# Computing every second gate product of two ConvFFNs as a split product

## The edit

The gate products of odd units (11 of 22 in each ConvFFN) become split products. Their slabs join the list of slabs to be cut. VectorE adds high and low into a buffer g_sum, and GpSimd multiplies that by r into the input of the taps, which VectorE did before.

```diff
+def split_gate(key):
+    return key[0] == "g" and key[2] % 2 == 1
+SPLIT_PRODUCTS = [key for key in ORDER if key[0] in SPLIT_KINDS or split_gate(key)]
...
 # TensorE
-                    product(("g", l, j), main(NORM_AT[norm]), T - NORM_AT[norm],
+                    if split_gate(("g", l, j)):
+                        split_product(("g", l, j), x_split, x16)
+                    else:
+                        product(("g", l, j), main(NORM_AT[norm]), T - NORM_AT[norm],
...
 # ScalarE
                 for j in range(FF):
                     q = UNIT0[l] + j
+                    if split_gate(("g", l, j)):
+                        split_highs("g", l, j)
+                        read_low("g", l, j, scale=1 / W_SCALE)
                     tap0(q, cst("conv_f_w", 3 * (FF * l + j)), begin("up", l, j))
                     read_low("up", l, j)
                     act.wait_ge(conv_done, q + 1)
...
 # GpSimd
+                    if split_gate(("g", l, j)):
+                        pool.wait_ge(evacuated, emptied("g", l, j))
+                        o, own = begin("g", l, j), g_sum[:, j // 2 % 2, :]
+                        nc.gpsimd.tensor_tensor(cin(q)[:, 2 + o:2 + SEG_A], own[:, o:SEG_A],
+                                                r_rows[:, frames(o)][:, 0:SEG_A - o], ALU.mult).then_inc(g_scaled, 1)
+                        nc.gpsimd.tensor_tensor(cin(q)[:, C_B:CIN], own[:, SEG_A:T], r_rows[:, frames(SEG_A)],
+                                                ALU.mult).then_inc(g_scaled, 1)
                     pool.wait_ge(silu_done, FF * l + j + 1)
...
 # VectorE
+                    if split_gate(("g", l, j)):
+                        high, low = read_split("g", l, j)
+                        gates = FF // 2 * l + j // 2
+                        if gates >= 2:
+                            dve.wait_ge(g_scaled, 2 * (gates - 1))
+                        dve.scalar_tensor_tensor(g_sum[:, j // 2 % 2, o:T], high, 1 / W_SCALE, low, ALU.mult,
+                                                 ALU.add).then_inc(evacuated, 1)
+                        split_lows("g", l, j)
                         split_lows("up", l, j)
+                        dve.wait_ge(g_scaled, 2 * (gates + 1))
+                        gap3(q, cst("state_f", 2 * at, 2))
+                    else:
...
                     taps_and_factor(q, lambda k: cst("conv_f_w", 3 * at + k), H_SCALE, "up", l, j)
                     if j:
                         hidden_half(l, j - 1)
```

More of the change, by code:

```diff
@@ L126 @@
 F16_MAX = 65504.0
-SPLIT_PRODUCTS = [key for key in ORDER if key[0] in SPLIT_KINDS]
+def split_gate(key):
+    return key[0] == "g" and key[2] % 2 == 1
+SPLIT_PRODUCTS = [key for key in ORDER if key[0] in SPLIT_KINDS or split_gate(key)]
 SPLIT_SLABS = sorted({t // 8 for key in SPLIT_PRODUCTS
@@ L178 @@
 Y_DVE, Y_TILES = 6, 3
-_READS = np.cumsum([2 if key[0] == "g" else 1 for key in ORDER])
+_READS = np.cumsum([2 if key[0] == "g" and not split_gate(key) else 1 for key in ORDER])
 def begin(*key):
@@ L249, in build @@
         x16 = sbuf("x16", KD * T, F16)[:].rearrange("p (m n) -> p m n", m=KD)
+        g_sum = sbuf("g_sum", 2 * T)[:].rearrange("p (i n) -> p i n", i=2)
         low_sum = sbuf("low_sum", 2 * T)[:].rearrange("p (i n) -> p i n", i=2)
@@ L339, in build @@
         gap_ready = sem("gap_ready")
+        g_scaled = sem("g_scaled")
         first_tap = sem("first_tap")
@@ L559, in ffn @@
                 for j in range(FF):
-                    product(("g", l, j), main(NORM_AT[norm]), T - NORM_AT[norm],
-                            (lambda k: pe.wait_ge(xg_ready, KD * norm + k + 1)) if j == 0 else None)
+                    if split_gate(("g", l, j)):
+                        split_product(("g", l, j), x_split, x16)
+                    else:
+                        product(("g", l, j), main(NORM_AT[norm]), T - NORM_AT[norm],
+                                (lambda k: pe.wait_ge(xg_ready, KD * norm + k + 1)) if j == 0 else None)
                     if j == 1:
@@ L1204, in ffn @@
                     unit_free(q)
-                    out = read("g", l, j)
                     o = begin("g", l, j)
[L1207 to L1211, removed]
-                    at = FF * l + j
-                    gap3(q, cst("state_f", 2 * at, 2))
-                    if j:
-                        split_lows("up", l, j)
+                    at = FF * l + j
+                    if split_gate(("g", l, j)):
[6 more added lines that the diff above has]
+                        split_lows("g", l, j)
+                        split_lows("up", l, j)
+                        dve.wait_ge(g_scaled, 2 * (gates + 1))
+                        gap3(q, cst("state_f", 2 * at, 2))
+                    else:
+                        out = read("g", l, j)
+                        dve.tensor_tensor(cin(q)[:, 2 + o:2 + SEG_A], out[:, 0:SEG_A - o], r[:, o:SEG_A],
+                                          ALU.mult).then_inc(evacuated, 1)
+                        dve.tensor_tensor(cin(q)[:, C_B:CIN], out[:, SEG_A - o:T - o], r[:, SEG_A:T],
+                                          ALU.mult).then_inc(evacuated, 1)
+                        dve.wait_ge(evacuated, emptied("g", l, j) - 1)
+                        gap3(q, cst("state_f", 2 * at, 2))
+                        if j:
+                            split_lows("up", l, j)
                     taps_and_factor(q, lambda k: cst("conv_f_w", 3 * at + k), H_SCALE, "up", l, j)
```

## The program it belongs to

```python
def conv_ffn(h, past_f, w_up, conv_w, w_down):
    z = h @ w_up
    g, up = jnp.split(z, 2, axis=-1)
    gc, new_past_f = causal_dwconv(g, past_f, conv_w)      # 3 taps along the frames
    return (jax.nn.silu(gc) * up) @ w_down, new_past_f
```

## Where the time went without the edit

| what | value |
|---|---|
| time, median of 3 runs | 393.32 us (392.74 to 393.9) |
| span of the profiled execution, slowest core (6) | 421.0 us, granted TensorE clock 0.840 |
| span of core 0 in it | 400.9 us, granted clock 0.910 |
| busy share on core 6: PE, DVE, ACT, POOL | 94%, 71%, 52%, 38% |
| one unit of the first ConvFFN on core 0 (clock 1.00) | 3.45 us, idle time of DVE ahead of the gate 0.39 us |
| one unit of the second ConvFFN on core 0 (clock 0.81) | 3.93 us, idle time of DVE ahead of the gate 0.98 us |

### One profiled run, no edit

How to read it: one execution, slowest core, us unless ns; L and a number is a source line. 1 busy time by engine, 2 the same in 40 slices (tenths; PEclk the granted TensorE clock), 3 DMA queues, 4 the chain that set the end, 5 groups by cost and what they waited for, 6 DMA issues and landing times.

```text
span 421.0 us, 8960 instructions; the slowest of 8 cores (400.9 to 421.0 us)
## 1 busy us (share of the span) xinstructions
PE 394.2 (94%) x3138; PEld 372.7 (89%) x3138; DVE 298.7 (71%) x748; ACT 219.8 (52%) x482; POOL 158.6 (38%) x353
## 2 busy tenths in 40 slices
PE   6999985999999999999999999799999999999980
PEld 5994574999999999989999999799999999989980
DVE  1399999464867677688895887255877677787851
ACT  3324540574654555568885551463655555576720
POOL 1259877053632322341623455243522322330111
PEclk9988875788888888889999999888888888888885
DMA  8999892467898988999999999787877877895004
GB/s 214 337 299 358 294 325 53 129 216 222 246 266 251 274 261 253 272 268 316 332 334 240 304 313 323 197 261 241 297 248 258 293 260 252 273 269 210 1 2 52
DMA packets 30956, 103.27 MB, mean 245 GB/s; under 512 B 4576, under 2 KB 6240, under 8 KB 30816
## 3 DMA queue, kind: packets, MB, share of 16 engines
q1 hardware_dynamic: 28736, 100.56, 77.0%
q10 hardware_dynamic: 2176, 2.15, 2.4%
HBM read 101.85 MB, written 0.84 MB: 244 GB/s over the span
## 4 chain that ended last, share of the span: by engine, by line
PE 74%; DVE 10%; issue 4%; POOL 4%; DMA 3%; ACT 2%; SPq 1%; ACTq 0%; DVEq 0%; POOLq 0%
PE psum L406 34%; PE psum L426 26%; PE psum L435 13%; DVE conv L1002 4%; DMA hv<-xv_in 3%; DVE conv L999 1%; DVE w_lo L1155 1%; POOL conv L815 1%; POOL a_in L826 1%; POOL hidden L889 1%; PE psum L456 1%; SPq L377 1%; DVE v_rows L1068 0%; SPq L366 0%; PE psum L529 0%
## 5 line engine op out<-in xcount | busy, mean ns | idle before, releaser
L406 PE MATMUL psum<-xg,ring 128*128 128x138 f32 (+3 forms) x1024 | 157.0, 315 | 2.4 <-DMA ring<-slabs 1.5
L406 PEld LDWEIGHTS psum<-xg,ring 128*128 128x128 f32 x1024 | 146.4, 216 | 4.7 <-DMA ring<-slabs 2.0
L1155 DVE SCALAR_TENSOR_TENSOR w_lo<-ring,w_hi 128x1024 f16<-128x1024 f32 x104 | 127.5, 1245 | 0.0
L649 ACT ACTIVATE w_hi<-ring 128x1024 fp32r<-128x1024 f32 x104 | 107.5, 1046 | 5.5 <-PE psum L426 3.0
L426 PE MATMUL psum<-x_split,w_hi 128*128 128x272 f32 (+1 forms) x480 | 80.9, 316 | 0.0
L426 PEld LDWEIGHTS psum<-x_split,w_hi 128*128 128x128 f32 x480 | 69.4, 211 | 0.0
L426 PE MATMUL psum<-hidden,w_hi 128*128 128x272 f32 (+1 forms) x352 | 61.7, 316 | 1.8 <-POOL hidden L889 1.8
L879 POOL TENSOR_TENSOR result<-silu,factor 128x104 f32<-128x104 f32 (+1 forms) x44 | 19.1, 435 | 114.0 <-ACT silu L738 105.6
L426 PEld LDWEIGHTS psum<-hidden,w_hi 128*128 128x128 f32 x352 | 51.0, 208 | 2.3 <-POOL hidden L889 2.3
L685 ACT ACTIVATE conv_out<-conv_in,const 128x136 f32<-128x136 f32 (+1 forms) x52 | 21.2, 408 | 46.4 <-DVE conv_in L1107 46.4
L435 PE MATMUL psum<-x,w_lo 128*128 128x136 f16 (+1 forms) x480 | 42.9, 238 | 0.0
(11 more groups left out here) (109 smaller groups left out, 460.4 us busy)
## 6 DMA issues: line engine op xcount, KB each, us to landing
ring<-slabs SPq DMA_DIRECT2D x188, 512.0 KB, 5.8
mix_w<-mix ACTq DMA_DIRECT2D x1, 828.0 KB, 12.6
hv<-xv_in SPq DMA_DIRECT2D x1, 768.0 KB, 11.8
x_all<-x_in SPq DMA_DIRECT2D x4, 168.0 KB, 6.9
y<-xg SPq DMA_DIRECT2D x2, 201.0 KB, 5.5
ln_v_rows<-lnv ACTq DMA_DIRECT2D x1, 384.0 KB, 8.5
bias_s<-bs ACTq DMA_DIRECT2D x1, 276.0 KB, 13.9
const<-consts ACTq DMA_DIRECT2D x1, 258.0 KB, 6.4
```

The source lines that it names most:

```text
L406: last = nc.tensor.matmul(psum[:, bank(*key), 0:n], tile(FIRST_TILE[key] + k), rhs(k), start=k == 0, stop=k == ks - 1)
L649: nc.scalar.activation(w_hi[:, s % SPLIT_DEPTH, :], slab(n), ACT.Copy, scale=W_SCALE).then_inc(w_hi_ready, 1)
L1155: dve.scalar_tensor_tensor(w_lo[:, i, :], slab(SPLIT_SLABS[s]), W_SCALE, w_hi[:, i, :].bitcast(F32), ALU.mult, ALU.subtract).then_inc(w_lo ...
```

## Expected

The prediction took a closed loop between VectorE and ScalarE to bound the ConvFFNs: 11 x 1.9 plus 11 x 2.9, about 53 us more, less some 5 us from a better clock; it gave 440 us, range 420 to 456 us.

## On the chip

The kernel now needs 22.1% more time.

The changed kernel takes 481.48 us (median of 4 runs, 477.88 to 490.69) against 393.03 us of the kernel before. The ratio is 1.221, with a 95% interval of 1.2145 to 1.2275.

The account below looks back on a forecast made before the run.

Parts of the forecast that it names:

- TensorE's saving counts for nothing: In both ConvFFNs the change takes about 0.4 us from TensorE per split gate, at most some 9 us, without setting the pace.
- The ring: Odd ConvFFN units: VectorE and ScalarE wait on each other, some 7 us whatever TensorE does; about 9.8 us per pair.
- The base of the second ConvFFN: Second ConvFFN before the change: 7.86 us per pair, so about 9.8 us after adds 11 x 1.9 us.
- A better clock gives 5 us back: TensorE, waiting for low parts, may keep a better clock behind the ConvFFNs' closed loop and give some 5 us back.
- GpSimd's two products cost nothing: In the split gates' row scaling, GpSimd's two products lie beneath VectorE's low parts and add no time.
- The way to the other side: ScalarE's copies run far enough ahead, TensorE keeps the lead, 9 us come off: about 385 us; chance of faster 0.07.

## Review

### Why the prediction was right about the mechanism and wrong about the size

**Main cause.** In an odd unit VectorE and ScalarE wait for each other in a ring that TensorE has no part in. After the last tap of the even unit ScalarE makes SiLU, two high parts of weight slabs, and only then the copy of the gate's second half, for which VectorE waits (26.1 us in the first ConvFFN). VectorE then adds, makes two low parts of slabs, and only then the gap step (gap3 in the diff), for which ScalarE's first tap waits (36.9 us there); the other taps follow it. The two ConvFFNs take 215.6 us together against 137.4 before, 78.2 us more, while the span of the slowest core grew by 85.5 (394.3 to 479.8 us). With both engines' lists reordered and all work kept, 48.7 us of the 78.2 went away (166.9 us; the row scaling was put back on VectorE in it, which alone was worth 3.7 us). With 8 of the 1024 columns of the gates' low parts made in that order, another 20.0 went (146.9 us); 9.5 us were not taken apart. Taken away in this order, the order of the lists is the larger share, and VectorE's added low part, 1.21 us each on an engine that is busy for 93% of the time even with the lists reordered, the smaller. The low parts were not left out in the list as changed, where their share may be another.

**TensorE's saving counts for nothing: right.** A split gate was forecast to be 0.4 us shorter on TensorE than a plain one, at a granted clock of 0.81. At a clock of 0.99 it is 0.26 us: 1.84 us for a plain gate (149.20 to 151.04 on core 0 after) against 1.58 for a split one (154.40 to 155.98). But TensorE waits 35.6 us for low parts in the first ConvFFN alone, so none of it is seen.

**The ring: right in kind, short by 0.46 us a pair.** The forecast was some 7 us for an odd unit, 2.9 for an even one, 9.8 for the pair; measured are 7.52, 2.74 and 10.26. The listed terms of the odd unit (0.81, 2.08, 0.4, 2.44 and 1.4 us) add up to 7.13, and with 2.95 for the even one to 10.1, so 9.8 is less than its own terms give. In the odd unit, on core 0 after, the way from the last tap to the first high part took 1.03 us (0.81 in the forecast), the high parts up to the copy 1.89 (2.08), the copy up to the sum 0.48 (0.4), the sum 0.21 (left out), the low parts up to the gap step 2.72 (2.44), and the way from there to the last tap 1.19 (1.4). Over 21 pairs the 0.46 us are some 10 us. That the ring and not the amount of work sets the pace was shown by moving ScalarE's copy of the gate alone: past one high part the ratio went from 1.221 to 1.158, past both to 1.128, with not one instruction less.

**The base of the second ConvFFN: wrong, some 15 us.** This is the step that failed, with the one on the clock below. The forecast added its loss to a time of 393 us, but took as the base 7.86 us per pair, two units from the middle of the stretch on a core whose granted clock was 0.81 there. In another execution of the kernel before, at 396.24 us and a clock of 1.00 there, the second ConvFFN took 67.9 us, 6.47 per pair. The stage before is bound by TensorE, which had no gap in it at either clock, and it took 79.1 us at 0.81 and 67.9 at 1.00; the ring took 107.9 us at a clock of 0.99 on core 0 and 108.0 at 0.83 on core 5. So a loss of 1.9 us per pair was forecast there and 3.8 came: with 10.26 in place of 9.8 already counted, the base alone is 1.39 us for each of 10.5 pairs, some 15 us. Of these 11 are the clock (79.1 against 67.9 us); the other 3 come from the first units of the stretch, which are shorter than those in its middle (2.72 to 2.94 us for the first three against 3.93, from SiLU to SiLU). In the first ConvFFN, where the clock was 1.00, only this second error stands: 6.90 against 6.62, 3 us.

**A better clock gives 5 us back: wrong in sign.** Outside the ConvFFNs core 5, the slowest, took 108.3 and 41.5 us after, at clocks of 0.88 and 0.76; the other execution of the kernel before took 103.0 and 36.8 us on its slowest core, at 0.98 and 0.95. That is 10 us more and not 5 less, so this term was wrong by some 15 us. Core 0 of the same execution after took 104.3 and 40.4 us, at 0.96 and 0.78, 5 us more. With 10 for the ring and 18 for the base this makes some 43 us, less 2 for counting 11 pairs where a stretch holds 10.5; 41 us were missing.

**GpSimd's two products cost nothing: nearly right.** With the scaling back on VectorE at the same place the ConvFFNs were 3.7 us shorter, 0.18 us per pair. Two low parts took 2.57 us with GpSimd's products beside them and 2.35 without.

**The way to the other side** was that ScalarE runs far enough ahead for VectorE not to wait. It did not: VectorE waited 2.4 us for ScalarE in each of 11 odd units of the first ConvFFN.

### What to carry to other kernels

An added step is priced by its place in the fixed lists of the engines: write down who waits for whom around one unit, and if the arrows close without the engine that leads, the sum around the ring is the new pace, whatever the busy shares say. A result that the other engine waits for goes ahead of work that nobody needs soon; here that, with the gap step ahead of the low parts and the row scaling back on VectorE, took back 48.7 of 78.2 us. It still did not make the change pay (a ratio of 1.078 to the kernel before), with VectorE busy for 77.61 of 83.60 us. And a base is read at the clock of the timed runs, over the whole stretch: here the stage that TensorE bound took 79.1 us at 0.81 and 67.9 at 1.00, and the ring of the two other engines took the same 108 us at 0.83 and 0.99.

### What was not expected of the hardware

A small GpSimd product takes as long as VectorE's low part when it falls beside one. Three rows of core 0 after: a GpSimd product of 128x32 alone, then a low part and GpSimd's copy of four columns that begins with it.

```profile
150.50 0.25 POOL L895 TENSOR_TENSOR result<-silu,factor 128x32 f32<-128x32 f32 x1
...
157.70 1.21 DVE L1176 SCALAR_TENSOR_TENSOR w_lo<-ring,w_hi 128x1024 f16<-128x1024 f32 x1
157.70 1.25 POOL L894 COPY new_f<-conv_in 128x4 f32<-128x4 f32 x1
```

The product alone takes 0.25 us. The row scaling's product of the same size took 1.23 us beneath a low part (at 154.11 us in the same trace), and the copy of four columns, 0.19 us elsewhere, took 1.25 us, as long as the low part next to it. The other way round the low parts became slower too, 2.57 us for two against 2.35. The Trainium skill, in "SBUF — State Buffer", section "Who interferes with whom", says that a VectorE instruction with two SBUF inputs contends with a GpSimd instruction that reads SBUF, as its second input comes through a read interface that the two share, and that the lock on what they share is exclusive. The low part has two SBUF inputs, the slab and its high part, and the 1.23 and 1.25 us agree with that.

TensorE with gaps was not always granted a better clock: on core 5 the first ConvFFN after ran at 0.83 with TensorE busy for 80.58 of 108.00 us, while the other execution of the kernel before ran it at 1.00 without a gap (69.50 of 69.50 us). In that execution of the kernel after, with the same program on every core, the clock from 110 to 200 us was 1.00 on cores 0 and 1 and 0.82 to 0.84 on cores 2 to 7. What decides between them was not looked into.
